# Attention units that hold both heads of a pair, with the cached K transposed by DMA

**Profiler page.** How to read it: one execution, slowest core, us unless ns; L and a number is a source line. 1 busy time by engine, 2 the same in 40 slices (tenths; PEclk the granted TensorE clock), 3 DMA queues, 4 the chain that set the end, 5 groups by cost and what they waited for, 6 DMA issues and landing times.

```text
span 1176.3 us, 20697 instructions; the slowest of 8 cores (1156.2 to 1176.3 us)
## 1 busy us (share of the span) xinstructions
PE 1027.6 (87%) x6872; PEld 593.4 (50%) x6872; DVE 558.6 (47%) x915; ACT 456.5 (39%) x791; POOL 292.0 (25%) x304
## 2 busy tenths in 40 slices
PE   1679998999998989888999789889887896989996
PEld 1344444555454433345654477667665674634442
DVE  2575215555566600685147655555555453413333
ACT  2353223454553223443122355555644445622111
POOL 1133102212246610222034333344244222000000
PEclk9989998999999999998999899999989898999998
DMA  9985122344442499007919547989898869123431
GB/s 223 212 197 88 41 92 91 104 142 141 132 151 77 85 182 184 4 1 110 173 31 119 67 64 108 154 133 154 144 129 119 118 103 167 26 103 143 159 137 71
DMA packets 134950, 137.63 MB, mean 117 GB/s; under 512 B 42928, under 2 KB 122032, under 8 KB 129424
## 3 DMA queue, kind: packets, MB, share of 16 engines
q0 software_dynamic: 74320, 55.50, 36.1%
q1 hardware_dynamic: 60528, 80.82, 22.8%
HBM read 165.18 MB, written 26.54 MB: 163 GB/s over the span
## 4 chain that ended last, share of the span: by engine, by line
PE 67%; DMA 13%; DVE 8%; issue 6%; ACT 5%; POOL 1%; DVEq 0%; SPq 0%; ACTq 0%; POOLq 0%
PE ps L606 32%; PE ps L740 11%; PE ps L679 6%; PE ps L652 5%; DMA arena<-w_in 5%; PE ps L604 5%; DMA arena<-vscr 3%; PE ps L668 3%; DMA vscr<-arena 2%; PE ps L590 2%; DMA arena<-ck 1%; PE ps L616 1%; ACT arena L838 1%; DVE arena L934 1%; PE ps L689 1%
## 5 line engine op out<-in xcount | busy, mean ns | idle before, releaser
L606 PE MATMUL ps<-arena 128*128 128x512 bf16 (+1 forms) x2176 | 497.6, 386 | 33.9 <-DMA arena<-w_in 11.1
L606 PEld LDWEIGHTS ps<-arena 128*128 128x128 bf16 (+1 forms) x2176 | 210.4, 99 | 285.3 <-issue 56.5
L1119 POOL TENSOR_TENSOR arena<-arena 128x512 f32<-128x512 f32 (+1 forms) x68 | 101.9, 1499 | 305.6 <-ACT arena L782 305.5
L679 PE MATMUL ps<-arena 128*128 128x344 bf16 (+1 forms) x768 | 150.7, 326 | 8.1 <-DVE arena L1024 8.1
L838 ACT ACTIVATE arena<-ps 128x512 bf16<-128x512 f32 x160 | 94.5, 593 | 131.8 <-PE ps L652 131.3
L740 PE MATMUL ps<-arena 128*128 128x512 bf16 (+1 forms) x576 | 126.2, 382 | 4.3 <-DVE arena L1061 4.3
L1016 DVE TENSOR_TENSOR arena<-arena 128x512 bf16<-128x512 bf16 x160 | 76.8, 481 | 108.9 <-ACT arena L838 108.4
L920 DVE TENSOR_TENSOR arena<-arena 128x256 f32<-128x256 f32 (+1 forms) x68 | 70.3, 1034 | 120.3 <-ACT arena L782 117.9
L652 PE MATMUL ps<-arena 128*128 128x64 bf16 (+2 forms) x592 | 104.3, 306 | 4.1 <-DVE arena L992 3.3
L668 PE MATMUL ps<-arena 128*128 128x128 bf16 (+2 forms) x736 | 86.1, 263 | 23.2 <-DMA arena<-vscr 14.2
L679 PEld LDWEIGHTS ps<-arena 128*128 128x128 bf16 x768 | 80.4, 105 | 38.0 <-issue 10.8
(11 more groups left out here) (108 smaller groups left out, 985.9 us busy)
## 6 DMA issues: line engine op xcount, KB each, us to landing
arena<-w_in POOLq DMA_DIRECT2D x10, 2048.0 KB, 24.6
arena<-x_halo SPq DMA_DIRECT2D x16, 1024.0 KB, 8.0
arena<-x_own SPq DMA_DIRECT2D x16, 1024.0 KB, 5.7
vscr<-arena SPq DMA_DIRECT2D x48, 192.0 KB, 1.9
arena<-w_in POOLq DMA_DIRECT2D x8, 1024.0 KB, 15.8
arena<-ck POOLq DMA_DIRECT2D x32, 256.0 KB, 7.8
arena<-cv POOLq DMA_DIRECT2D x32, 256.0 KB, 10.7
y_own<-arena SPq DMA_DIRECT2D x8, 1024.0 KB, 4.8
```

Source lines behind the costliest of these rows:

```text
L606: ins = E.matmul(out=nbank(k)[0:nt, :], lhsT=xnT[:, j, t0:t0 + nt], rhs=W[:, j, :], start=(j == 0), stop=(j == 15))
L679: ins = E.matmul(out=gbank(g), lhsT=WG[w % 3][:, j, cs:cs + 128], rhs=xnT[:, j, t0:t0 + nt], start=(j == 0), stop=(j == 15))
L1119: E.tensor_tensor(out=rt_.rearrange("p (h f) -> p h f", h=8)[0:nt], in0=raw_.rearrange("p (h f) -> p h f", h=8)[0:nt], in1=C, op=ALU.mult) ...
```

**Starting point.**

| | before |
|---|---|
| time, median of 3 runs | 1182.88 us (1173.35 to 1186.43) |
| the profiled execution's own time | 1177.84 us |
| its span on the slowest core | 1176.3 us (the cores: 1156.2 to 1176.3) |
| busy: PE, DVE, ACT, POOL | 87%, 47%, 39%, 25% |
| chain that ended last, by engine | PE 67%, DMA 13%, DVE 8%, issue 6%, ACT 5% |
| PE busy from 100 to 400 us | 292.28 us of 300 |
| PE busy from 760 to 820 us | 52.00 us of 60, at granted clock 0.94 |
| PE busy from 940 to 1,000 us | 46.51 us of 60, at granted clock 0.90 |
| DMA share from 100 to 400, and from 760 to 820 us | 0.31, and 0.98 |

**Task.**

```python
z = rms_norm(x, norm_g) @ w_in                    # 2048 -> 7168
q, k, v, ga, u, vc, gb = split(z)                 # each 1024 wide
# group A: 16 heads x 64, rotary; three causal patterns (window, dilation)
# (128, 1), (512, 4), (2048, 16), merged by their softmax denominators
o_a = combine([attend(q, k, v, w, d) for (w, d) in patterns])
# the 4 sample positions of a sequence attend to cache_k, cache_v (2048 past rows)
o_s = combine([attend(q_s, [cache_k, k_s], [cache_v, v_s], w, d) ...])
# group B: chunked gMLP gating
o_b = gelu(u) * (tril(w_s) @ layer_norm(gelu(vc)) + b_s)
y = rms_norm(x + concat([o_a * silu(ga), o_b * silu(gb)]) @ w_out, final_g)
# outputs: y (prompt, sample), the rotated k, the v, and vc of the samples
```

**Modification.**

- A unit now holds one tile of keys for both heads of a pair. One matmul of the scores multiplies a tile of K with the queries of both heads (zero-padded, side by side), so 296 score matmuls replace 592; the 736 matmuls with V remain. The accumulators take four banks, and are copied out once for each of the 8 pairs, one half by ScalarE, the other by VectorE. Their denominators are closed by two Ln and one Exp of ScalarE, and the final multiply moves from GpSimd to VectorE.
- Cached K is cast to bf16 into DRAM during the projections, and later loaded by a transposing DMA, so that the transposes of TensorE (L689) and VectorE's copies of them (L1041) go. The sample scores take turns in the two banks of the units, and the sample results go into whichever gate bank is idle.
- `w_out` is cast to bf16 into DRAM during the projections as well, and read from there.
- The multiply that reads a gate tile out of its bank (`GY`) is split from the one that applies it (`GM`), and comes earlier.

```diff
@@ -142,6 +142,10 @@
         for q in range(4, 10):
             if k == LAST_OF_P[PREV_PIECE[q]] + 1:
                 ev.append(('W', q))
+        if FIRST_MID <= k and (k - FIRST_MID) % 6 == 0 and (k - FIRST_MID) // 6 < 8:
+            ev.append(('PC', (k - FIRST_MID) // 6))
+        if k >= FIRST_OF_P[4] and (k - FIRST_OF_P[4]) % 7 == 0 and (k - FIRST_OF_P[4]) // 7 < 8:
+            ev.append(('PW', (k - FIRST_OF_P[4]) // 7))
...
     for u in range(160):
-        h, i = u // 10, u % 10
+        h, i = u // 20, u % 20
+        if h < 7 and i == 10:
+            ev.append(('QZ', h + 1))
         ev.append(('QK', u))
+        if ns < 32 and u >= 4 + 4.65 * ns and ns - np_ < 2:
+            ev.append(('SQ', ns))
+            su.append(u)
+            ns += 1
+        if made < len(late) and late[made][0] <= u:
+            ev.append(('GY', late[made][1]))
+            made += 1
+            ngy += 1
...
-        if h >= 1 and i == 0 and h < 15:
-            ev.append(('QZ', h + 1))
+        if np_ < ns and u >= su[np_] + 3 and 2 <= gpos % 16 <= 11 and ngy >= gpos // 16:
+            ev.append(('SP', np_, gpos // 16))
+            np_ += 1
+            if np_ % 2 == 0 and np_ // 2 + 1 < 16:
+                ev.append(('CL', np_ // 2 + 1))
+            if np_ == 32:
+                ev.append(('WO', 8))
         if h >= 1 and i == 1:
             ev.append(('XC', h - 1))
-        if h >= 1 and i == 2:
-            ev.append(('FIN', h - 1))
-        if late and late[0][0] <= u and not (h >= 1 and i in (1, 2)):
+        if h >= 1 and i in (2, 3, 4):
+            ev.append(('FIN', h - 1, i - 2))
+        if h >= 1 and i in (6, 7):
+            ev.append(('FM', h - 1, i - 6))
+        if late and made and u >= late[0][0] + (3 if GTILES[late[0][1]][0] == 'a' else 0):
             ev.append(('GM', late.pop(0)[1]))
...
-    ev += [('PV', 158), ('PV', 159), ('XC', 15)]
-    ev += [('GM', g) for (_, g) in late]
+    ev += [('PV', 158), ('PV', 159), ('XC', 7)]
+    ev += [('GY', g) for _, g in late[made:]]
+    ev += [('GM', g) for _, g in late]
     for g in range(NG - 3, NG):
-        ev += [('G', g, 0, 16), ('GE', g)]
+        ev += [('G', g, 0, 16), ('GE', g), ('GY', g)]
         if g == NG - 3:
-            ev.append(('FIN', 15))
+            ev += [('FIN', 7, part) for part in range(3)] + [('FM', 7, e) for e in range(2)]
     ev += [('GM', g) for g in range(NG - 3, NG)]
...
+SLOTS = [(e[0], e[1]) for e in ORDERA if e[0] in ('QK', 'SQ')]
+SLOT_OF = {e: n for n, e in enumerate(SLOTS)}
+SP_TILE = {e[1]: e[2] for e in ORDERA if e[0] == 'SP'}
+SP_BEFORE = {g: max([it for it in SP_TILE if SP_TILE[it] < g], default=None) for g in range(NG)}
...
+    kscr = nc.dram_tensor("kscr", [4, 1024, 1024], BF16, kind="Internal").ap()
+    woscr = nc.dram_tensor("woscr", [D, D], BF16, kind="Internal").ap()
     vscr = nc.dram_tensor("vscr", [3072, 8 * 192], BF16, kind="Internal").ap()
 
     w_in_v = w_in.rearrange("(j p) c -> p j c", p=128)
-    w_out_v = w_out.rearrange("(j p) c -> p j c", p=128)
+    w_out_v = woscr.rearrange("(j p) c -> p j c", p=128)
...
-        XY = ps[:, 0:1024]
-        pkt = psb[:, 6 * 1024:7 * 1024].rearrange("p (m c) -> p m c", m=8)
-        pSs = [ps[:, 7 * 512 + 96 * i:7 * 512 + 96 * i + 72].rearrange("p (m q) -> p m q", m=9) for i in range(2)]
-        pNs = [ps[:, 7 * 512 + 96 * i + 72:7 * 512 + 96 * i + 80] for i in range(2)]
-        pDs = [ps[:, 7 * 512 + 96 * i + 80:7 * 512 + 96 * i + 88] for i in range(2)]
-
+        XY = ps[:, 0:2048].rearrange("p (e t) -> p e t", e=2)
...
+        def ps_slot(n):
+            return ps[:, (4 + n % 2) * 512:(5 + n % 2) * 512]
+
         def ps_unit(u):
-            return ps[:, (2 + u % 2) * 512:(3 + u % 2) * 512]
+            return ps_slot(SLOT_OF['QK', u])
+
+        def ps_sample(it):
+            return ps_slot(SLOT_OF['SQ', it])[:, 0:72].rearrange("p (m q) -> p m q", m=9)
 
         def gbank(g):
-            return ps[:, (4 + g % 2) * 512:(4 + g % 2) * 512 + GTILES[g][3]]
+            return ps[:, (6 + g % 2) * 512:(6 + g % 2) * 512 + GTILES[g][3]]
+
+        def sample_out(it):
+
+            c = (6 + (SP_TILE[it] + 1) % 2) * 512
+            return ps[:, c:c + 8], ps[:, c + 8:c + 16]
...
-            i = u % 10
-            if i < 2:
-                return [(sl(8 * i + s, 128, 16), sl(8 * i + s, 64, 16), 64 * s, 64) for s in range(8)]
-            if i == 2:
-                return [(slice(1920, 2048), slice(0, 128), 0, 128), (slice(2944, 3072), slice(896, 1024), 128, 128), (slice(2048, 2176), slice(0, 256), 256, 256)]
...
+            i = u % 20
+            if i < 4:
+                return [(sl(4 * i + s, 128, 16), sl(4 * i + s, 64, 16), 128 * s, 64) for s in range(4)]
+            if i == 4:
+                return [(slice(1920, 2048), slice(0, 128), 0, 128), (slice(2944, 3072), slice(896, 1024), 256, 128)]
+            if i < 12:
+                m = i - 5
+                return [(slice(2048 + 128 * m, 2176 + 128 * m), slice(128 * m, 128 * m + 256), 0, 256)]
+            r = i % 4
+            if i < 16:
+                return [(sl(2048 + r, 128, 4), sl(r, 256, 4), 0, 256)]
+            return [(sl(2560 + r, 128, 4), sl(512 + r, 128, 4), 0, 128), (sl(1536 + r, 128, 4), sl(r, 128, 4), 256, 128)]
...
-                        ins = E.matmul(out=ps_unit(u)[:, c:c + nq], lhsT=KT[:, hp, kt], rhs=QZ[:, e, qs], start=True, stop=True)
+                        ins = E.matmul(out=ps_unit(u)[:, c:c + 2 * nq].rearrange("p (e q) -> p e q", e=2), lhsT=KT[:, hp, kt], rhs=QZ[hp % 2][:, :, qs], start=True, stop=True)
...
-                    for n, (vt, pc, oc) in enumerate(unit_values(u)):
-                        ins = E.matmul(out=XY[:, oc], lhsT=Vt[:, vt, 64 * e:64 * e + 128], rhs=PTf[u % 3][:, pc], start=(u % 10 == 0 and n < 2), stop=False, skip_group_check=True)
+                    for e in range(2):
+                        for n, (vt, pc, oc) in enumerate(unit_values(u, e)):
+                            ins = E.matmul(out=XY[:, e, oc], lhsT=Vt[:, vt, 64 * e:64 * e + 128], rhs=PTf[u % 3][:, pc], start=(u % 20 == 0 and n < 2), stop=False, skip_group_check=True)
...
                             E.wait_ge(s_gf, g - 1)
+                        if SP_BEFORE[g] is not None:
+                            E.wait_ge(s_sos, SP_BEFORE[g] + 1)
-                elif ev[0] == 'SS' and ev[2] == 1:
-                    it = ev[1]
-                    qi, sub = it // 2, it % 2
-                    E.wait_ge(s_kc[qi % 2], 32 * (qi // 2 + 1))
-                    if it >= 1:
-                        E.wait_ge(s_ktc, it)
-                    for m in range(8):
-                        ins = E.transpose(out=pkt[:, m, :], in_=Kc[qi % 2][:, m, 128 * sub:128 * sub + 128], identity=ident)
-                    ins.then_inc(s_strs, 1)
-                elif ev[0] == 'SS' and ev[2] == 2:
+                elif ev[0] == 'SQ':
...
+                    E.wait_ge(s_kc[it // 2 % 2], 16 * (it // 4 + 1))
+                    E.wait_ge(s_qs, 11)
+                    n = SLOT_OF['SQ', it]
+                    if n >= 2:
+                        E.wait_ge(s_exp, n - 1)
                     for m in range(8):
-                        E.matmul(out=pSs[s][:, m, :], lhsT=KTc[s][:, m, :], rhs=QsBD[:, b, hp, :], start=True, stop=True)
...
+                        E.matmul(out=ps_sample(it)[:, m, :], lhsT=KTq[it // 2 % 2][:, it % 2, 128 * m:128 * m + 128], rhs=QsBD[:, b, hp, :], start=True, stop=True)
+                elif ev[0] == 'SP':
+                    it, g = ev[1], ev[2]
+                    hp = it // 8 * 2 + it % 2
                     qi, sub, s = it // 2, it % 2, it % 2
+                    pN, pD = sample_out(it)
-                    if it >= 2:
-                        E.wait_ge(s_sos, it - 1)
+                    if it >= 1:
+                        E.wait_ge(s_sos, it)
+                    if g >= 1:
+                        E.wait_ge(s_gf, g)
                     for m in range(8):
-                        E.matmul(out=pNs[s], lhsT=Vc[qi % 2][:, m, 128 * sub:128 * sub + 128], rhs=PTs[s][:, m, :], start=(m == 0), stop=False)
...
+                elif ev[0] == 'XC':
+                    hp = ev[1]
+                    E.wait_ge(s_pv, 20 * (hp + 1))
+                    if hp >= 1:
+                        E.wait_ge(s_fm, 4 * hp)
+                    E.activation(out=XYc[0], in_=XY[:, 0, :], func=AF.Copy).then_inc(s_xc, 1)
...
+                        E.wait_ge(s_fm, 4 * hp)
+                    E.activation(out=rD[0:64, :], in_=XYc[0][64:128, :], func=AF.Ln).then_inc(s_ln, 1)
...
+                    E.activation(out=rD[64:128, :], in_=XYc[1][0:64, :], func=AF.Ln).then_inc(s_ln, 1)
-                    E.activation(out=rD[npp, :], in_=XYc[e][dpp, :], func=AF.Ln).then_inc(s_ln, 1)
-                    E.wait_ge(s_ln, h + 1)
-                    E.activation(out=rD[npp, :], in_=rD[npp, :], func=AF.Exp, scale=-1.0).then_inc(s_rd, 1)
+                    hp = ev[1]
```

(133 more changed lines are left out.)

185 lines of the change are left out of this document (68 added, 117 removed).

**After the run.** Change in run time: +0.91%.

The changed kernel takes 1185.64 us (median; 1182.38 us the fastest run) against 1174.33 us for the kernel before, measured side by side: a ratio of 1.0091, with a 95% interval of 1.0072 to 1.0111. It is 0.9% slower, where 1138 us had been forecast. (Ratios leave out runs in which the chip granted one half of the cores a lower clock; the medians quoted do not, so a median and a ratio need not agree to the digit.)

What follows compares the result with a forecast made beforehand. The prediction took TensorE to set the pace in the attention stage, where all the time had to come from. From 1183 us it took 64 us of savings and added 20 us of costs: about 1138 us, range 1105 to 1182.

Steps and rivals of the forecast that it cites:

- the deduction of 20 us: Attention stage: about 20 us taken off the 64 us gain for VectorE's added work, shared gate banks and casts competing with loads.
- VectorE's new multiply: Attention stage: GpSimd's final multiply moves to VectorE, about 20 us of new work, 32 pieces at half of 1,331 ns.
- casts that compete with loads: Ahead of the attention stage: casts compete with weight loads, priced only within about 20 us for all new costs.
- The term for the scores: Attention stage, TensorE: fewer score matmuls save 19 us over 32 far units and about 13 over the other 128.
- The total for the stage: Attention stage: some 64 us saved from transposes, scores and head-end stalls, less about 20 us of new costs.
- the transposes: Attention stage, TensorE: transposes of cached K leave its path, 20.0 us for 232 of 256, so about 22 us.
- The stalls at a head's end: Attention stage: multiply with V waits for a 1,225 ns copy; eight stalls go, eight use two engines, about 10 us.
- The feared way to the other side: Attention stage: 16 transposing loads at 25 us each, not overlapping, last 400 us; kernel near 1,220 us; slower by over 1%: 0.14.

**Why the prediction was wrong.**

- **The main cause.** The changed kernel is slower by 0.9% because a stall that its own order makes eats the gain of the attention stage, while casts ahead of the stage delay it by about 10 us. The order places the samples' multiply with cached V right behind the end of a gate tile, into the bank of that tile, and TensorE stands still 31 times, 44.8 us in all on the slowest core, until VectorE has read the bank out; behind many of these waits TensorE runs slower for some microseconds, and the mean granted clock in the stage falls from 0.95 to 0.88. With that multiply placed a unit later and nothing else changed, the wait fell from 43.6 to 7.5 us on core 1, the clock rose to 0.97, the stage fell from 362.2 to 312.3 us, and the kernel took 1151.26 us, 2.3% under the kernel before. On core 1 the stage got 48.8 us shorter. The same 2,441 recorded matmuls were busy for 285.4 us instead of 305.6, so 20 us are the higher clock; the idle time fell by 28.5 us, which is 36 us of this wait less some 8 us by which other waits grew.
- **The step that failed: the deduction of 20 us.** The prediction took 20 us off for all new costs: VectorE's new multiply, sample results that hold a gate bank, and casts that compete with loads. In place of these 20 us the runs show about 50 for the stall with its clock and about 10 for the casts. The price of VectorE's multiply was about right, 723 ns a piece where 666 had been estimated. For the banks, the prediction saw that samples and gates now share them, but thought only of the next gate tile waiting for the sample, which cost TensorE at most 1.4 us in the traces read here. The wait went the other way, the sample for the gate tile, and could have been read from the diff: the sample's place in the list needs the read-out of the bank to be issued at the same unit or before, while the read-out itself stands behind three ScalarE passes of about 0.49 us each, an exponential of about 0.6 us and a mask of 0.43 us.
- **The clock was not in the sum.** The prediction counted durations at the clock of before. Five gate matmuls took 0.93 us ahead of a stall and 1.49 us behind it. The Trainium skill, "TensorE: Matmul & The Clock Gate", section "A second HAM failure mode: psum-queue depth-cycling", says that a kernel that cycles through PSUM banks and idles briefly between groups of matmuls makes the clock swing between its two levels and loses throughput by it. The traces here agree: mean granted clock 0.88 with the 31 stalls, 0.97 with the multiply placed later.
- **The casts were under-priced.** Casts alone, added to the kernel before, moved the end of the projections from 658.0 to 672.0 us and left the attention stage at 364.9 us against 364.6. Without the cast of `w_out` the projections of the changed kernel ended at 663.2 instead of 668.5 us. The prediction held that the time has to come from the attention stage, as no work of TensorE changes in the projections, and had the casts compete with weight loads. Most transfers landed later, stores of 192 KB in 7.8 us instead of 2.4 with the casts alone; but TensorE's wait for weights did not grow (11.1 us before, 10.7 after, core 1). What grew are its waits for two of ScalarE's read-outs in the projections, of v and of vc, together 16.7 us before and 26.0 after (medians over the cores). The read-out of v stands behind ScalarE's waits for stores; the one of vc stands behind VectorE's wait for the load of the norm's constants, 7.8 us before and 13.8 after. That these two paths carry the delay is read from the traces; no run tests it.
- **The term for the scores was wrong, 32 us that hardly exist.** The prediction took the number of matmuls and weight loads for the price of a unit: 0.55 us instead of 1.15 for a far unit, whose keys and queries are every sixteenth row, in four matmuls instead of eight, and 0.25 instead of 0.38 for any other in one instead of two. (Over 128 units the latter gives 16.6 us, not the 13 in the sum.) Measured, a far unit took 1.12 us in four matmuls and 1.16 in eight. The 0.38 us holds for neighbouring rows alone, and stayed; units of every fourth row had taken 0.59 us and more before the change, and took 0.61 to 0.64 after it. All score matmuls of core 1 were busy for 104.3 us before, for 101.8 with the multiply placed later, and for 103.9 with each of them split again, and the split moved the kernel only from a ratio of 0.9771 to 0.9803, inside both intervals.
- **The total for the stage came out near, by other terms.** With the stall gone the stage is 52 us shorter than before, 364.6 to 312.3 us, where 64 us less a deduction of 20 had been forecast. That is luck in part. On core 1, of 58 us, 25 are busy time: the transposes, 22.4 us in the trace before, were priced rightly, and the scores gave about 2. The other 33 us are idle time that went, mostly waits that the sum did not contain: in the kernel before TensorE waited for V from DRAM for 14.2 us, for masked sample scores 11.3 us, for the copies of transposed K 7.6 us, for gate banks 8.1 us. The stalls at a head's end, in the sum with 10 us, were 6.8 us. (The sum also began at 1183 us, where the kernel before took 1174.33 us side by side, and comes to 1139, not 1138.)
- **The feared way to the other side did not happen.** The transposing loads took 10.9 us at the median, not 25, and in the changed kernel a single wait of 1.7 us, on one of the eight cores, was for them. The Trainium skill, "Advanced Engine Details and Errata", section "DMA Advanced Topics", says that transposing DMAs on this chip are as fast as plain ones. By the time to landing these traces do not agree, and the measurement decides: 512 KB (1,024 rows of 256 two-byte values) took 10.9 us, beside 6.1 us for plain loads of 512 KB in the same stage, from another queue. The transposing loads bind only once the stall is gone: the samples' scores then waited for them for up to 14.4 us in the kernel with the scores split again, and up to 23.3 us in one that read `w_out` as f32 besides.

**What to carry to other kernels.**

In a static order, a step that writes into another step's buffer has to stand behind the whole chain that frees it, with the other engines' passes counted in time, not merely behind the point at which the freeing is issued; here a wait of 1.4 us on average, 31 times, cost its sum and the clock as well. Work that is moved ahead into a stage with idle DMA share is not free if the stage's own loads and stores use the same DMA engines: look at their time to landing, not at the share. And price a matmul by its columns and their layout, from a row with the same layout, before counting on fewer matmuls.

**What the runs showed of the hardware.**

- Idle times of TensorE of 0.23 to 2.69 us (the 31 waits on the slowest core of the changed kernel) were often, but not always, followed by matmuls at a lower granted clock. Around a wait of 1.17 us it fell from 1.00 to 0.64, and four matmuls of 352 columns took 1.26 us behind it where five took 0.93 us ahead of it. Behind a wait of 0.52 us, from 731 to 736 us, it was 0.50, the lower level; behind waits of 1.58 and 1.11 us, from 720.2 to 727 and from 741 to 747 us, it was 1.00. The length of the single wait does not settle it.
- Scores of 512 columns took 1.12 to 1.16 us where keys and queries are every sixteenth row, 0.61 to 0.66 us where they are every fourth, and 0.38 to 0.41 us where they are contiguous; at the same number of matmuls (four of 128 columns) it was 1.12, 0.66 and 0.41 us. The Trainium skill, "SBUF — State Buffer", section "Door 1: The DMA port swizzle (why `[64,N]` ≈ `[32,N]`)", says that reads which skip to a new 16-byte line at every element pay a penalty, so that bf16 may be strided by 8 for free. The time at a stride of 16 agrees; the time at a stride of 4, which should be free by that limit, does not, and the measurement decides. Whether it is the keys or the queries that cost was not separated.
- A transposing DMA of 512 KB from DRAM landed in 10.9 us (median of 15), in a stage in which the DMA share was 0.84 (core 0, 690 to 970 us); plain loads of 512 KB landed there in 6.1 us.
